# Products of bf16 zeros on TensorE in three stages of an encoder layer, and seven value copies two items later

## The chip, the cores and the metric

The kernel runs on one Trainium2 chip as one program on 8 cores. The cores do not talk to one another: each works on its own 174 tokens and repeats what it needs of the other tokens. The time is device microseconds of the slowest core of one execution. Below, PE is TensorE (PEld its weight loads), DVE VectorE, ACT ScalarE, POOL GpSimd, SP SyncE (the engine that issues the DMAs here). PEclk in a row is the granted clock of TensorE; in this kernel it stands at one of two levels, 0.50 (1.2 GHz) and 1.00 (2.4 GHz), and a value between the two is a mean over a stretch.

## The reference

One layer of an encoder on two sequences (16 meta tokens, and 256 or 1024 tokens), width 1024. A joint input projection feeds two groups of heads: a bidirectional RWKV-7 recurrence (8 heads of 64) and a differential attention (4 heads). Their outputs go through one output projection, then a SwiGLU part follows. Cut to what matters here:

```python
def encoder_layer(x, p, lambda_init):
    n = rms_norm(x, p['ln1_g'])
    proj = n @ p['w_in']
    rkv = centred_conv(proj[..., :3 * RWKV_WIDTH], p['conv_rkv'])
    ya = rwkv7_mixer(n, r, k, v, p)                 # r, k, v: thirds of rkv
    yb = diff_attention(qd, kd, vd, p, lambda_init) # qd, kd, vd: the rest of proj
    x = x + jnp.concatenate([ya, yb], axis=-1) @ p['w_out']
    n2 = rms_norm(x, p['ln2_g'])
    return x + (jax.nn.silu(n2 @ p['w_gate']) * (n2 @ p['w_up'])) @ p['w_down']

def step(S, inp):                                   # inside rwkv7_mixer, both directions
    rt, wt, kt, vt, at, bt = inp
    sa = jnp.einsum('bhij,bhj->bhi', S, at)
    S = S * wt[:, :, None, :] + sa[..., None] * bt[:, :, None, :] + vt[..., None] * kt[:, :, None, :]
    return S, jnp.einsum('bhij,bhj->bhi', S, rt)

def partial_rope(x):                                # inside diff_attention, on q and k
    return jnp.concatenate([x1 * cos - x2 * sin, x2 * cos + x1 * sin, rest], axis=-1)
```

## The kernel before

The program runs through five stages, one after the other on every core. Times are those of the slowest core, core 7.

`project` (0 to 303 us): RMS norm, input projection, convolution.

`recurrence_operands` (303 to 456 us) makes the operands of the recurrence in two blocks.

- *The rate stage* (303 to 388 us) works on 12 items (`NI`), each the 128 rows of a head pair by a third of the grid (406 columns): gates and decays through small bf16 products (L1139), then, in its late half, on each item a chain of inverse (ACT L1217), decay (ACT L1223) and growth (ACT L1228) with VectorE's products around them (L1266 and others, `rate_rn`). In the same loop ScalarE copies transposed value tiles out of PSUM (`keep_late_v`, L1193, `rate_v_turn<-rate_own_ps`); these are seven, one per item from item 0. TensorE makes the transposed tile (L1169) after the bonus and gate products, alternating between two banks `own_ps`, and waits for the copy of two earlier. SyncE stores the copied tiles to DRAM for the chain.
- *The products stage* (388 to 456 us) walks 21 slots (`SLOTS`; a slot is a chunk of the sequence in scan order; the last six, 15 to 20, are the core's own, from `FWD0` on). For a slot, GpSimd places the right operands (semaphores `a_placed`, `si_made`), TensorE multiplies (L1370, `slot_inner_ps`; eight products of 128x128; for own slots also L1375, `slot_with_r_ps`), VectorE masks the result (L1433, semaphore `masked`), ScalarE copies (`bk_copied`), SyncE stores the slot's left block to DRAM (`left_scratch`). PSUM is used again after four slots for n < 15, after two for the own slots.

`attention` (456 to 628 us): sums of squares of q and k on TensorE (`square_sums`), then rotary products (`rope`, L748 and the line behind it, f32, 128x348 into `att_scores_ps`), for which GpSimd and VectorE make the operands `att_with_cos` and `att_with_sin`; then scores, softmax and values.

`chunk_chain` (628 to 735 us): the recurrence over the same 21 slots, each waiting for the state of the one before. In a slot, TensorE computes `bst` (L1541, 16 products of 64x64 in two halves q), ScalarE copies it (semaphores `bst_copied`), TensorE computes `u` (L1553), ScalarE copies it (`u_copied`), TensorE computes `s` (L1567), and VectorE adds the decayed state that GpSimd made and hands on the next state (`state_in`, L1692; at slots 2, 5, 8, 11 and 14, the `BREAKS`, through L1676 or L1683, with a cap that can cut the state there). Own slots issue two more groups of products, y1 (L1547, into the bank `y1_ps`, named `chain_y_ps` in rows) and y2. SyncE loads each slot's left block (512 KB, `early_room<-left_scratch`) and turned values ahead, into rings that are free again when the slot that used them has made its `s`. Behind slot 20 the passes are joined, normalised and go into the attention output products.

`feed_forward` (735 to 908 us): 704 and 352 products of 128x128 by 174 columns, TensorE throughout.

A PSUM bank holds 512 f32 of each partition. `Ctx(nc, "all")` is the space that lives for the whole program.

Of the kernel before, what the change touches and what calls it, by code (L numbers as in the profile page):

```python
# [28 lines left out]
P = 128  # L29
# [136 lines left out]
def paired_pass(nc, out, lhsT, both, high, start, stop):  # L166

    w = high.shape[-1]
    lh, ll = lhsT
    nc.tensor.matmul(out[:, 0:2 * w], lh, both, start=start, stop=False)  # L170
    return nc.tensor.matmul(out[:, 0:w], ll, high, start=False, stop=stop)


def project(nc, g):
# [443 lines left out]
def attention(nc, g):  # L618
# [16 lines left out]
    with Ctx(nc, "att") as c:  # L635
# [77 lines left out]
        with nc.Block() as block:  # L713
# [20 lines left out]
            def _(pe):  # L734
# [15 lines left out]
                    mm(out, g.const("swap"), width(with_sin, i), start=False, stop=True).then_inc(roped, 1)  # L750
                for i in range(NI):
                    square_sums(i)
                for i in range(NI):
                    rope(i)

# [286 lines left out]
def recurrence_operands(nc, g):  # L1042
# [10 lines left out]
    with Ctx(nc, "ops") as c:  # L1053
# [6 lines left out]
        with Ctx(nc, "rate") as e:  # L1060
# [32 lines left out]
            with nc.Block() as block:  # L1093
# [17 lines left out]

                @block.gpsimd
                def _(pool):
                    nc.gpsimd.tensor_copy(k_own[:, :, :], g.k[:, :, own]).then_inc(k_kept, 1)

                    nc.gpsimd.memset(g.r_ops[:, :, :, CH:PADDED], 0.0)
# [69 lines left out]
                def _(act):  # L1186
# [42 lines left out]
                    for i in range(NI + 1):  # L1229
                        if i < NI:  # L1230
                            invert(i)
                            decays(i)
                            if V_ON_DVE + i < len(PAIRS):
                                keep_late_v(V_ON_DVE + i)
                        if i:
                            grows(i - 1)
                    nc.scalar.activation(g.total[:, :, :].rearrange("p s f -> p f s"),
# [72 lines left out]
        with Ctx(nc, "slot") as e:  # L1310
# [28 lines left out]
            with nc.Block() as block:  # L1339
# [15 lines left out]
                def _(pe):  # L1355
                    mm = nc.tensor.matmul
                    for n in range(SLOTS):
                        pe.wait_ge(a_placed, n + 1)
                        pe.wait_ge(si_made, n + 1)
                        back = 4 if n < FWD0 else 2  # L1360
                        if n >= back:
                            pe.wait_ge(masked, 2 * (n - back + 1))
                            pe.wait_ge(bk_copied, n - back + 1)
                        for f in range(FT):
                            if n % SC == 0:
                                pe.wait_ge(a_grown, grown_for(n, f))
                                if n or f >= GROWN_EARLY:
                                    pe.wait_ge(k_grown, grown_for(n, f) - GROWN_EARLY)
                            for h in range(2):
                                last = mm(banks(n)[h][:, f * P:(f + 1) * P], pair(n, f, h), right_of[n % RING][HALVES[h], f, :, :].rearrange("p k t -> p (k t)"),  # L1370
                                          start=True, stop=True)
# [74 lines left out]
def chunk_chain(nc, g):  # L1446
# [7 lines left out]
    with Ctx(nc, "chain") as c:  # L1454
# [33 lines left out]
        with nc.Block() as block:  # L1488
# [22 lines left out]
            def _(pe):  # L1511
# [20 lines left out]
                for n in range(SLOTS):  # L1532
# [4 lines left out]
                    for q in range(2):  # L1537
# [5 lines left out]
                        if own >= 0:  # L1543
                            if own and q == 0:
                                pe.wait_ge(y1_copied, own)
                            for f, h in HEADS_OF[q]:
                                last = mm(y1_ps[HALVES[h], f * HD:(f + 1) * HD], g.r_ops[HALVES[h], own, f, :], x(HALVES[h], n, h, f),  # L1547
                                          start=True, stop=True)
                            last.then_inc(y1_done, 1)
                    for q in range(2):  # L1550
                        pe.wait_ge(bst_copied[q], n + 1)
                        for f, h in HEADS_OF[q]:
                            last = mm(u_ps[q][HALVES[h], at(f)], g.tri[HALVES[h], n, f, :], bst[HALVES[h], f, :], start=True, stop=True)  # L1553
                        last.then_inc(u_done[q], 1)
                    if n == SLOTS - 1:

                        pe.wait_ge(y_added, RSLOTS - 1)
# [3 lines left out]
                    for q in range(2):  # L1561
# [4 lines left out]
                        for f, h in HEADS_OF[q]:  # L1566
                            last = mm(s_ps[q][HALVES[h], at(f)], bk[s][:, h, f, :], x(every, n, h, f), start=True, stop=True)  # L1567
                        last.then_inc(s_done[q], 1)
                    if own >= 0:
                        if own:  # L1570
                            pe.wait_ge(y_added, own)
# [312 lines left out]
def encoder(nc, g):  # L1884
# [7 lines left out]
    with Ctx(nc, "all") as whole:  # L1892
        g.par, g.small = whole.sb("par", (P, NPAR)), whole.sb("small", (P, NSMALL))
        g.dirsel = whole.sb("dirsel", (P, SLOTS))
        with Ctx(nc, "rwkv") as kept:
            g.hidg = kept.sb("hidg", (P, 2, OWN))
            g.total = kept.sb("total", (P, SLOTS, FT))
# [123 lines left out]
```

## Time and profile before

| what | value |
|---|---|
| runs shown | 910.06 and 980.26 us, median 945.16 |
| profiled execution | 910.45 us (span of core 7: 908.7 us) |
| spans of the eight cores in it | 892.8 (core 2) to 908.7 us (core 7) |
| mean granted clock of the cores | 0.839 to 0.857 |
| TensorE busy | 750.6 us, 83% of the span |
| its weight loads | 664.9 us |
| VectorE busy | 491.8 us, 54% |
| ScalarE busy | 290.4 us, 32% |
| GpSimd busy | 280.8 us, 31% |

The share of busy time is a mean over stages with different limits: TensorE is busy nearly without a break in `project` and `feed_forward`, and with gaps in the three stages between. The chain that ended last runs back through the feed-forward products only, so what precedes them is read stage by stage, from the idle time ahead of an instruction and what ended it.

### The profile page before, as it was taken

How to read it: one execution, taken by the hardware profiler on the slowest of the kernel's cores; microseconds unless marked ns; L12 is line 12 of the kernel's file. 1: busy time of each engine (PE TensorE's matmuls, PEld its weight loads, DVE VectorE, ACT ScalarE, POOL GpSimd, SP SyncE). 2: the span in 40 equal slices, each digit the busy share in tenths (PEclk: the TensorE clock that was granted, in tenths of full speed). 3: DMA queues.
4: the chain of work that ended last, by engine and by line, in shares of the span. 5: the costliest groups of instructions: out<-in, count | busy, mean ns of one | idle time of the engine just before them, and what ended most of it. 6: DMA issues, size and time to landing. Idle time of an engine off the chain costs nothing. (4 is left out here: it accounts for less than half of the span.)

```text
span 908.7 us, 15078 instructions; the slowest of 8 cores (892.8 to 908.7 us)
## 1 busy us (share of the span) xinstructions
PE 750.6 (83%) x5874; PEld 664.9 (73%) x5874; DVE 491.8 (54%) x911; ACT 290.4 (32%) x625; POOL 280.8 (31%) x425
## 2 busy tenths in 40 slices
PE   3969999999999598164668565897888999999998
PEld 2969999999999135054625243686667899999998
DVE  5965959687721255897738899745433441111000
ACT  5430112111111277858662233422333432000000
POOL 0000414233200263794136888531333201110000
PEclk9969999999999699576777766755555999999999
DMA  6511242341421401345352000102567346667771
GB/s 181 160 47 47 87 134 81 117 148 51 151 81 46 160 1 46 76 172 200 140 168 81 23 1 0 70 2 61 171 195 257 103 167 215 225 225 218 206 216 45
DMA packets 41393, 108.52 MB, mean 119 GB/s; under 512 B 5123, under 2 KB 17363, under 8 KB 41078
## 3 DMA queue, kind: packets, MB, share of 16 engines
q1 hardware_dynamic: 32610, 99.61, 34.3%
q10 hardware_dynamic: 8712, 7.95, 2.7%
q8 instruction: 47, 0.77, 0.4%
q14 instruction: 24, 0.20, 0.1%
HBM read 85.68 MB, written 21.86 MB: 118 GB/s over the span
## 5 line engine op out<-in xcount | busy, mean ns | idle before, releaser
L161 PE MATMUL proj_bank_ps<-proj_x_parts,proj_wl 128*128 128x352 f32 x480 | 159.2, 332 | 20.6 <-DVE proj_x_parts L556 14.6
L162 PE MATMUL proj_bank_ps<-proj_x_parts,proj_wh 128*128 128x352 f32 x480 | 157.8, 329 | 0.0
L163 PE MATMUL proj_bank_ps<-proj_x_parts,proj_wh 128*128 128x352 f32 x480 | 157.5, 328 | 0.0
L161 PEld LDWEIGHTS proj_bank_ps<-proj_x_parts,proj_wl 128*128 128x128 f32 x480 | 92.5, 193 | 22.5 <-DVE proj_x_parts L556 15.1
L1835 PE MATMUL ffn_bank_ps<-ffn_n,late_w 128*128 128x174 f32 x704 | 104.5, 310 | 0.0
L1835 PEld LDWEIGHTS ffn_bank_ps<-ffn_n,late_w 128*128 128x128 f32 x704 | 104.2, 189 | 0.0
L162 PEld LDWEIGHTS proj_bank_ps<-proj_x_parts,proj_wh 128*128 128x128 f32 x480 | 92.5, 193 | 0.0
L163 PEld LDWEIGHTS proj_bank_ps<-proj_x_parts,proj_wh 128*128 128x128 f32 x480 | 92.5, 193 | 0.0
L341 ACT CAST proj_wh<-proj_w 128x1024 fp32r<-128x1024 f32 x32 | 33.1, 1046 | 155.2 <-DVE proj_w L444 61.9
L428 POOL TENSOR_TENSOR proj_left<-proj_raw,proj_taps 128x348 f32<-128x348 f32 (+1 forms) x28 | 23.2, 829 | 182.1 <-DVE proj_raw L472 125.4
L1636 POOL TENSOR_TENSOR chain_kept<-early_room,rwkv_total 64x128 f32<-64x128 f32 x84 | 33.4, 397 | 84.6 <-DVE early_room L1692 33.0
L1370 PE MATMUL slot_inner_ps<-slot_right,ops_a_kd 64*128 64x128 f32 x224 | 23.4, 361 | 36.9 <-POOL slot_right L1410 21.4
L1846 PE MATMUL ffn_bank_ps<-ffn_h,late_w 128*128 128x174 f32 x352 | 52.3, 310 | 0.6 <-DVE ffn_h L1867 0.6
L1846 PEld LDWEIGHTS ffn_bank_ps<-ffn_h,late_w 128*128 128x128 f32 x352 | 52.1, 189 | 0.8 <-issue 0.8
L1799 POOL TENSOR_TENSOR ffn_silu_rms<-ffn_silu,ffn_rstd 128x174 f32<-128x174 f32 x22 | 12.2, 552 | 121.4 <-ACT ffn_silu L1789 121.4
L1370 PEld LDWEIGHTS slot_inner_ps<-slot_right,ops_a_kd 64*128 64x128 f32 x224 | 19.9, 255 | 40.0 <-POOL slot_right L1409 28.6
L449 DVE TENSOR_TENSOR proj_wl<-proj_w,proj_wh 128x1024 fp32r<-128x1024 f32 x32 | 41.2, 1288 | 7.3 <-ACT proj_wh L341 7.3
L711 POOL TENSOR_TENSOR att_inv<-att_inv,att_tmp 128x31 f32<-128x31 f32 (+15 forms) x62 | 36.2, 583 | 4.8
L709 POOL TENSOR_TENSOR att_tmp<-early_room,att_inv 128x31 f32<-128x31 f32 (+15 forms) x62 | 35.9, 579 | 4.8
L1541 PE MATMUL chain_bst_ps<-early_room 128*64 128x64 f32 x336 | 25.0, 306 | 13.6 <-DVE early_room L1676 5.3
L1789 ACT ACTIVATE ffn_silu<-ffn_gate 128x174 f32<-128x174 f32 x22 | 7.7, 349 | 89.1 <-DVE ffn_gate L1864 89.1
L773 PE MATMUL att_turn_ps<-all_small,att_room 87*116 87x87 f32 x72 | 10.7, 320 | 29.2 <-DVE att_room L992 29.2
(321 smaller groups left out, 1495.0 us busy)
## 6 DMA issues: line engine op xcount, KB each, us to landing
proj_w<-in_w_in SPq DMA_DIRECT2D x24, 512.0 KB, 3.5
late_w<-in_w_gate SPq DMA_DIRECT2D x22, 512.0 KB, 4.8
late_w<-in_w_up SPq DMA_DIRECT2D x22, 512.0 KB, 4.9
left_scratch<-slot_left SPq DMA_DIRECT2D x21, 512.0 KB, 2.6
early_room<-left_scratch SPq DMA_DIRECT2D x21, 512.0 KB, 3.8
late_w<-in_w_down SPq DMA_DIRECT2D x16, 512.0 KB, 4.7
late_w<-in_w_out SPq DMA_DIRECT2D x8, 512.0 KB, 5.0
prep_k<-in_x SPq DMA_DIRECT2D x6, 528.0 KB, 8.0
```

Source lines behind the costliest of these rows:

```text
L161: nc.tensor.matmul(out, ll, rh, start=start, stop=False)
L162: nc.tensor.matmul(out, lh, rl, start=False, stop=False)
L163: return nc.tensor.matmul(out, lh, rh, start=False, stop=stop)
L341: nc.scalar.copy(wh[p % PARTS][:, :, :], w[p % W_RING][:, :, :]).then_inc(cut_high, 1)
L449: tt(wl[p % PARTS][:, :, :], w[p % W_RING][:, :, :], wh[p % PARTS][:, :, :].bitcast(F32), ALU.subtract).then_inc(cut_low, 1)
L709: chained(eng.tensor_tensor(part, diag[:, grp, j + 1:BLK, j].unsqueeze(2).to_broadcast(shape), inv[:, grp, j, 0:cols].unsqueeze(1).to_broa ...
L711: chained(eng.tensor_tensor(under, under, part, ALU.add))
L1370: last = mm(banks(n)[h][:, f * P:(f + 1) * P], pair(n, f, h), right_of[n % RING][HALVES[h], f, :, :].rearrange("p k t -> p (k t)"), start= ...
L1541: last = mm(bst_ps[q][HALVES[h], at(f)], ak[s][:, h, f, :], x(every, n, h, f), start=True, stop=True)
L1636: last = nc.gpsimd.tensor_tensor(kept[rows, group[q], :], x(rows, n, h, group[q]), wide(g.total[rows, n, group[q]], 2, (64, GR, HD)), ALU. ...
L1835: last = mm(up_bank(b)[:, 0:OWN], w(i, k), n2[:, k, :], start=k == 0, stop=k == KT - 1)
L1846: last = mm(banks[m][:, 0:OWN], w(i, k), h[:, lo + k, :], start=lo + k == 0, stop=lo + k == FFT - 1)
```

## The change

A tile of zeros, `g.blank` (128x512, bf16), is added to the space that lives throughout; GpSimd sets it in the rate stage, ahead of its copy of the own keys. A new function `keep_busy` issues one product on TensorE: 128 of its columns as weights, all 512 as the moving side, into a PSUM bank whose content nobody reads before the next real product overwrites it. It is called at three places:

- in `attention`, eight times between `square_sums` and `rope`;
- in the products stage, once in each of the 21 slots, behind the wait for the bank and ahead of the waits for the right operands, which are moved behind it;
- in `chunk_chain`, in the 15 slots ahead of the own ones: behind bst, behind u, and (except in the last of them) behind s, 44 in all, into the bank that the own slots use for y1.

That makes 73 products. Apart from it, ScalarE's seven late value copies are issued with items 2 to 8 of the loop in place of items 0 to 6.

```diff
--- before.py
+++ after.py
@@ -169,6 +169,10 @@
     lh, ll = lhsT
     nc.tensor.matmul(out[:, 0:2 * w], lh, both, start=start, stop=False)
     return nc.tensor.matmul(out[:, 0:w], ll, high, start=False, stop=stop)
+
+
+def keep_busy(nc, g, bank):
+    nc.tensor.matmul(bank[:, 0:512], g.blank[:, 0:P], g.blank[:, :], start=True, stop=True)
 
 
 def project(nc, g):
@@ -750,6 +754,8 @@
                     mm(out, g.const("swap"), width(with_sin, i), start=False, stop=True).then_inc(roped, 1)
                 for i in range(NI):
                     square_sums(i)
+                for _n in range(8):
+                    keep_busy(nc, g, turn_ps[:, 0:512])
                 for i in range(NI):
                     rope(i)
 
@@ -1111,6 +1117,7 @@
 
                 @block.gpsimd
                 def _(pool):
+                    nc.gpsimd.memset(g.blank[:, :], 0.0)
                     nc.gpsimd.tensor_copy(k_own[:, :, :], g.k[:, :, own]).then_inc(k_kept, 1)
 
                     nc.gpsimd.memset(g.r_ops[:, :, :, CH:PADDED], 0.0)
@@ -1230,8 +1237,8 @@
                         if i < NI:
                             invert(i)
                             decays(i)
-                            if V_ON_DVE + i < len(PAIRS):
-                                keep_late_v(V_ON_DVE + i)
+                            if V_ON_DVE <= V_ON_DVE + i - 2 < len(PAIRS):
+                                keep_late_v(V_ON_DVE + i - 2)
                         if i:
                             grows(i - 1)
                     nc.scalar.activation(g.total[:, :, :].rearrange("p s f -> p f s"),
@@ -1355,12 +1362,13 @@
                 def _(pe):
                     mm = nc.tensor.matmul
                     for n in range(SLOTS):
-                        pe.wait_ge(a_placed, n + 1)
-                        pe.wait_ge(si_made, n + 1)
                         back = 4 if n < FWD0 else 2
                         if n >= back:
                             pe.wait_ge(masked, 2 * (n - back + 1))
                             pe.wait_ge(bk_copied, n - back + 1)
+                        keep_busy(nc, g, banks(n)[0])
+                        pe.wait_ge(a_placed, n + 1)
+                        pe.wait_ge(si_made, n + 1)
                         for f in range(FT):
                             if n % SC == 0:
                                 pe.wait_ge(a_grown, grown_for(n, f))
@@ -1547,11 +1555,15 @@
                                 last = mm(y1_ps[HALVES[h], f * HD:(f + 1) * HD], g.r_ops[HALVES[h], own, f, :], x(HALVES[h], n, h, f),
                                           start=True, stop=True)
                             last.then_inc(y1_done, 1)
+                    if own < 0:
+                        keep_busy(nc, g, y1_ps)
                     for q in range(2):
                         pe.wait_ge(bst_copied[q], n + 1)
                         for f, h in HEADS_OF[q]:
                             last = mm(u_ps[q][HALVES[h], at(f)], g.tri[HALVES[h], n, f, :], bst[HALVES[h], f, :], start=True, stop=True)
                         last.then_inc(u_done[q], 1)
+                    if own < 0:
+                        keep_busy(nc, g, y1_ps)
                     if n == SLOTS - 1:
 
                         pe.wait_ge(y_added, RSLOTS - 1)
@@ -1566,6 +1578,8 @@
                         for f, h in HEADS_OF[q]:
                             last = mm(s_ps[q][HALVES[h], at(f)], bk[s][:, h, f, :], x(every, n, h, f), start=True, stop=True)
                         last.then_inc(s_done[q], 1)
+                    if own < -1:
+                        keep_busy(nc, g, y1_ps)
                     if own >= 0:
                         if own:
                             pe.wait_ge(y_added, own)
@@ -1892,6 +1906,7 @@
     with Ctx(nc, "all") as whole:
         g.par, g.small = whole.sb("par", (P, NPAR)), whole.sb("small", (P, NSMALL))
         g.dirsel = whole.sb("dirsel", (P, SLOTS))
+        g.blank = whole.sb("blank", (P, 512), BF16)
         with Ctx(nc, "rwkv") as kept:
             g.hidg = kept.sb("hidg", (P, 2, OWN))
             g.total = kept.sb("total", (P, SLOTS, FT))
```

ScalarE in the late half of the rate stage. `rate_rn` is the inverse, `rate_before` the decay, `prep_k<-rate_incl` the growth, `rate_v_turn` the value copy. Before:

```order
L1217 ACTIVATE rate_rn<-rate_rn 128x406
L1223 ACTIVATE rate_before<-ops_sg 128x406
L1193 COPY rate_v_turn<-rate_own_ps 128x4x2x64
L1217 ACTIVATE rate_rn<-rate_rn 128x406
L1223 ACTIVATE rate_before<-ops_sg 128x406
L1193 COPY rate_v_turn<-rate_own_ps 128x4x2x64
L1228 ACTIVATE prep_k<-rate_incl 128x406
```

ScalarE at the same place of the changed program:

```order
L1224 ACTIVATE rate_rn<-rate_rn 128x406
L1230 ACTIVATE rate_before<-ops_sg 128x406
L1224 ACTIVATE rate_rn<-rate_rn 128x406
L1230 ACTIVATE rate_before<-ops_sg 128x406
L1235 ACTIVATE prep_k<-rate_incl 128x406
L1224 ACTIVATE rate_rn<-rate_rn 128x406
L1230 ACTIVATE rate_before<-ops_sg 128x406
L1200 COPY rate_v_turn<-rate_own_ps 128x4x2x64
```

The first copy stood behind item 0's inverse and decay; now five activations more, of items 1 and 2 and item 0's growth, stand ahead of it.

TensorE at the start of the chain, before (`bst0` and `bst1`, `u0` and `u1`, `s0` and `s1` are the two halves of a slot's products):

```order
L1510 UNCONDITIONAL_BRANCH
L1541 MATMUL chain_bst0_ps<-early_room 64x64 x4
L1541 MATMUL chain_bst1_ps<-early_room 64x64 x4
L1553 MATMUL chain_u0_ps<-chain_bst,solved_tri 64x64 x4
L1553 MATMUL chain_u1_ps<-chain_bst,solved_tri 64x64 x4
L1567 MATMUL chain_s0_ps<-early_room 64x64 x4
L1567 MATMUL chain_s1_ps<-early_room 64x64 x4
```

TensorE at the same place of the changed program (`chain_y1_ps<-all_blank` is a product of zeros):

```order
L1518 UNCONDITIONAL_BRANCH
L1549 MATMUL chain_bst0_ps<-early_room 64x64 x4
L1549 MATMUL chain_bst1_ps<-early_room 64x64 x4
L175 MATMUL chain_y1_ps<-all_blank 128x512
L1563 MATMUL chain_u0_ps<-chain_bst,solved_tri 64x64 x4
L1563 MATMUL chain_u1_ps<-chain_bst,solved_tri 64x64 x4
L175 MATMUL chain_y1_ps<-all_blank 128x512
L1579 MATMUL chain_s0_ps<-early_room 64x64 x4
L1579 MATMUL chain_s1_ps<-early_room 64x64 x4
L175 MATMUL chain_y1_ps<-all_blank 128x512
```

Behind each of a slot's three groups now stands one product of zeros, ahead of the next group and its wait.

## Rows read from the trace of the kernel before

**Rows 1.** Windows of core 7: stretch and length in us; busy time, counts; clock; DMA.

```profile
core 7: us, PE busy (x) PEld busy (x) DVE busy (x) ACT busy (x) POOL busy (x), PEclk, DMA share, GB/s
478.00:501.00 23.00, 20.10 (x64) 12.66 (x64) 20.03 (x38) 5.09 (x16) 15.71 (x22) 0.81 0.19 76
628.00:698.00 70.00, 57.02 (x768) 47.88 (x768) 28.45 (x92) 24.84 (x95) 25.48 (x64) 0.50 0.65 203
698.00:720.00 22.00, 19.59 (x469) 17.14 (x469) 8.50 (x26) 9.90 (x38) 7.90 (x20) 0.92 0.49 165
735.00:909.00 174.00, 168.54 (x1136) 168.04 (x1136) 22.84 (x70) 15.07 (x35) 12.15 (x22) 1.00 0.64 198
```

**Rows 2.** Timeline, core 7, TensorE: start, length, instruction, count, [idle before, releaser].

```profile
685.82 1.23 PE L1541 MATMUL chain_bst_ps<-early_room 128*64 128x64 f32 x16 [0.29 <-DVE early_room L1692]
686.98 1.13 PE L1553 MATMUL chain_u_ps<-chain_bst,solved_tri 64*64 64x64 f32 x16
688.30 1.25 PE L1567 MATMUL chain_s_ps<-early_room 128*64 128x64 f32 x16 [0.20 <-ACT early_room L1612]
689.78 1.22 PE L1541 MATMUL chain_bst_ps<-early_room 128*64 128x64 f32 x16 [0.23 <-DVE early_room L1692]
```

**Rows 3.** Timeline, core 6, TensorE, the chain at the high level.

```profile
622.67 0.98 PE L1541 MATMUL chain_bst_ps<-early_room 128*64 128x64 f32 x16 [0.29 <-DVE early_room L1692]
623.59 0.88 PE L1553 MATMUL chain_u_ps<-chain_bst,solved_tri 64*64 64x64 f32 x16
624.66 1.01 PE L1567 MATMUL chain_s_ps<-early_room 128*64 128x64 f32 x16 [0.20 <-ACT early_room L1612]
625.90 0.98 PE L1541 MATMUL chain_bst_ps<-early_room 128*64 128x64 f32 x16 [0.23 <-DVE early_room L1692]
...
630.91 0.45 PE L1541 MATMUL chain_bst_ps<-early_room 128*64 128x64 f32 x8 [1.02 <-DVE early_room L1676]
```

**Rows 4.** Windows of core 6 across its chain, columns as in rows 1.

```profile
622.50:632.50 10.00, 7.08 (x132) 5.22 (x134) 4.65 (x15) 4.36 (x17) 4.74 (x12) 1.00 0.64 205
632.50:687.00 54.50, 45.16 (x612) 37.91 (x614) 20.84 (x68) 19.61 (x75) 19.00 (x48) 0.50 0.63 212
687.00:720.00 33.00, 29.98 (x565) 26.96 (x562) 12.98 (x41) 16.39 (x53) 7.90 (x20) 1.00 0.33 109
```

**Rows 5.** Timeline, core 2, TensorE, the first two own slots of the chain.

```profile
679.10 0.69 PE L1541 MATMUL chain_bst_ps<-early_room 128*64 128x64 f32 x8 [1.00 <-DVE early_room L1683]
...
684.68 0.40 PE L1541 MATMUL chain_bst_ps<-early_room 128*64 128x64 f32 x8
685.01 0.45 PE L1547 MATMUL chain_y_ps<-early_room,solved_r_ops 64*64 64x64 f32 x8
...
688.42 0.40 PE L1541 MATMUL chain_bst_ps<-early_room 128*64 128x64 f32 x8
```

**Rows 6.** Timeline, core 7, TensorE, bf16 products of 406 columns in the rate stage.

```profile
305.51 0.52 PE L1139 MATMUL rate_z_ps<-prep_ind,prep_bias 6*128 6x406 bf16 x1
...
342.92 0.34 PE L1139 MATMUL rate_a_ps<-prep_ind,prep_bias 6*128 6x406 bf16 x1
```

**Rows 7.** Timeline, core 7, ScalarE and VectorE, late half of the rate stage.

```profile
361.86 0.59 ACT L1193 COPY rate_v_turn<-rate_own_ps 128x512 f32<-128x512 f32 x1 [3.56 <-PE rate_own_ps L1169]
...
362.92 0.64 DVE L1266 SCALAR_TENSOR_TENSOR rate_rn<-prep_k,rate_fixed,rate_rn 128x406 f32<-128x406 f32 x1 [3.77 <-ACT rate_rn L1217]
...
381.01 1.42 DVE L1266 SCALAR_TENSOR_TENSOR rate_rn<-prep_k,rate_fixed,rate_rn 128x406 f32<-128x406 f32 x1
```

**Rows 8.** Timeline, core 7, VectorE, own slots of the products stage.

```profile
432.98 0.41 DVE L1433 TENSOR_TENSOR solved_tri<-slot_inner_ps,all_small 64x256 f32<-64x256 f32 x1 [3.25 <-PE slot_with_r_ps L1375]
...
446.44 0.41 DVE L1433 TENSOR_TENSOR solved_tri<-slot_inner_ps,all_small 64x256 f32<-64x256 f32 x1 [1.16 <-PE slot_with_r_ps L1375]
...
451.89 0.42 DVE L1433 TENSOR_TENSOR solved_tri<-slot_inner_ps,all_small 64x256 f32<-64x256 f32 x1 [2.40 <-PE slot_with_r_ps L1375]
```

**Rows 9.** Timeline, core 7, TensorE, the first rotary product.

```profile
480.52 1.53 PE L748 MATMUL att_scores_ps<-att_with_cos,all_small 128*128 128x348 f32 x2 [4.94 <-POOL att_with_cos L926]
```

**Rows 10.** DMA issues, core 7, 660 to 700 us: tensors, queue, KB each, us to landing.

```profile
early_room<-left_scratch SPq DMA_DIRECT2D x9, 512.0 KB, 3.9
```

## The prediction

> **What bounds the kernel now.** I read the stages first: the busy time of each engine by stage on the slowest core [rows 1]. From 735 us on, TensorE is busy for 168.5 of 174 us at a granted clock of 1.00 (2.4 GHz): the feed-forward part is TensorE at its upper level, and nothing in the change touches it, so whatever is gained or lost ahead of it moves the end by as much. The chain, 628 to 720 us, is different. It is a loop through four engines (TensorE's bst, ScalarE's copy, TensorE's u, ScalarE's copy, TensorE's s, VectorE's sum, next slot), TensorE shows 57 of 70 us busy, and yet the granted clock is 0.50 (1.2 GHz) for the whole stretch. It rises only in the last six slots, which issue two more groups of products each (0.92 in 698 to 720).
>
> Next comes the timeline of TensorE in the chain. On core 7 at the low level one slot lasts 689.78 - 685.82 = 3.96 us: 1.16 from bst to u, 1.32 from u to s, 1.48 from s to the next bst [rows 2]. Core 6 ran the same code at the high level for ten microseconds [rows 4], and there a slot lasts 625.90 - 622.67 = 3.23 us: 0.92, 1.07 and 1.24 [rows 3]. So the clock is worth 0.73 us a slot, and there are 15 such slots. The reader should also see how core 6 lost the level: it stood at 1.00 through slots whose longest idle was 0.29 us and fell after the slot with the 1.02 us wait before the second half of bst (every third slot has one); from 687 us on, where slots carry 80 matmul records instead of 48, it held 1.00 to the end of the chain [rows 4].
>
> Third, the late half of the rate stage. ScalarE stands still for 3.56 us at 361.86 ahead of the first late value copy, because TensorE has the bonus and gate products in front of that transposition; VectorE then has its own 3.77 us hole and works through items 1 to 11 from 362.92 to 381.01, 1.81 us each [rows 7].
>
> **The change part by part.** *One product of zeros.* The trace of before has no 128x512 bf16 product; nearest are the bf16 products of 406 columns: 0.52 us at the low level, 0.34 at the high one [rows 6]. The difference, 0.18, is near 406 columns at 1.2 less 406 at 2.4 GHz (0.17), so the stream is 0.34 or 0.17 and some 0.17 us is fill that the next product can overlap. For 512 columns that makes 0.43 to 0.60 us (low) and 0.21 to 0.39 us (high); I take the middles, 0.51 and 0.30. The Trainium skill (TensorE: Matmul & The Clock Gate, "Back-to-back issue gap") gives 427 and 216 ns for 512 columns, my lower ends; by it the forecast below would be about 1 us lower, an estimate.
>
> *Chain: 44 zero products, three a slot in slots 0 to 13, two in slot 14.* At the high level eight bst records take 685.01 - 684.68 = 0.33 us [rows 5], so 16 take 0.66. With 0.30 behind them TensorE is free after 0.96, against 0.92 from bst to u; 0.96 against 1.07 from u to s fits; from s to bst, with ScalarE's second copy between the halves of s, I reckon 1.2 against 1.24. Cost: 0 to 0.2, taken 0.08 a slot, gain 0.73 - 0.08 = 0.65. At the low level there is no room: no idle is listed before u, 0.20 before s, 0.23 to 0.29 before bst [rows 2], so a slot grows by 0.51 + 0.31 + 0.25 = 1.07, to 5.03 us. Does the level rise? No run shows it with zeros. The nearest row is the own slots: on core 2 the first own slot starts at the low level and lasts 5.58 us, the next 3.74, and the level stays [rows 5]. The zeros give a slot three more pieces of work, much as the two further groups do in the own slots; I take it that the level rises within some 1.3 slots and holds. Sum: 1.3 x 1.07 - 13.7 x 0.65 = -7.5 us. The first own slot then starts high, 5.58 - 3.74 = 1.8 us, and core 7's second, partly low in 698 to 720, perhaps 0.5: -2.3. Chain: -9.8 us, between -13 (free zeros, 15 x 0.73 + 2.3) and +16 (level stays low, 15 x 1.07).
>
> Quicker slots ask for transfers sooner. A left block of 512 KB lands 3.9 us after its issue [rows 10]; it is issued when the slot three earlier has made its s, which leaves three slots of 3.2 less 2 us, over 7 us, so no slot should wait for one.
>
> *Late value copies two items on.* ScalarE's seven copies stay, but five activations (two each of inverse and decay, one grow; about 0.44 us apart) now stand ahead of the copy for which ScalarE waited: 2.2 us of work go into the 3.56 us hole. When that copy ends, item 3 is next instead of item 1: two items of 1.81 us are done, less what the other copies, now spread to item 8, cost against VectorE's pace. Gain between 2.2 and 3.6, taken 3.0; VectorE, continuous in the second half, sets the pace after. TensorE's later transpositions wait for these copies, and nobody waits for TensorE there; SyncE's stores of v are read a stage later.
>
> *Products stage: 21 zero products.* Each stands behind the wait for the bank and ahead of the wait for its operands. Slots 0 to 14 use a ring of four banks, so one product's delay hides behind ScalarE's three slots between. Slots 15 to 20 reuse a bank after two: there the zeros lie between ScalarE's copy and VectorE's masks. VectorE waits for TensorE at three of these six [rows 8], at the others it is still busy: 3 x 0.30 to 3 x 0.51 = 0.9 to 1.5 us, at most 6 x 0.51 = 3.1. If the level rises there, part of those waits (3.25, 1.16 and 2.40) goes. Taken: +0.7, between -4 and +3.1.
>
> *Ahead of the rotary products: eight zeros.* TensorE waits 4.94 us there for GpSimd [rows 9]; 8 x 0.30 to 8 x 0.51 = 2.4 to 4.1 us fit. The clock of the stretch behind that wait, 478 to 501 us, is 0.81 [rows 1]: 38% of 23 us, 8.7, were low, and at the high level they would be half as long, so at most 4.4 us are to be had. But the zeros leave the last of the wait empty, and VectorE is busy 20 of those 23 us, so it would soon be the one waited for. Taken -0.6, between 0 and -4.4. *GpSimd's memset* falls into a wait for the first scan; without that cover it would cost about half a microsecond.
>
> **Sum.** Against the profiled execution's own 910.45 us (span 908.7, 1.75 around it): -9.8 - 3.0 + 0.7 - 0.6 = -12.7, so 897.7 us. The shown median, 945.16, is of two runs, 910.06 and 980.26; the profiled execution is like the lower, and the forecast is for such executions.
>
> **The rivals.** *The level stays low* (other side, slower). For it: the chain's TensorE is busy 57 of 70 us and that did not lift it [rows 1]; zeros may not count as the own slots' data do. The Trainium skill's page on TensorE ("HAM oscillation — how this bites in real kernels") ties the fall of the clock to long idle gaps between bursts; the trace does not bear that out alone, since the chain's idles are near 1 us or less and the level is low. By that rule gaps this short cost no clock and filling them buys none. Price: chain +15.8, products +2.5, rate -3.0: 925 us. It turns to a loss once fewer than some 60% of the slots are high: 1.07 against 0.65 a slot. Against it: own slots do rise with more work. Chance 0.13.
>
> *The level flickers.* It falls after each third slot's wait, as on core 6, so one slot in three runs low: 10 x 0.65 against 5 x 1.07 is -1.2, own slots -1.0, the rest -2.9: 905 us. For it: that fall on core 6 [rows 3, 4]; against it: there the slot had no zeros. Chance 0.17.
>
> *The products stage and rotary products rise as well.* Chain -11, rate -3.3, products -4, rotary -1.7: 890.5 us. For it: three VectorE waits of 6.8 us in all [rows 8]; against it: long waits for ScalarE remain between slots. Chance 0.15. My forecast has 0.55.
>
> **Numbers.** 2% of 910.45 is 18.2 us, about what a measurement of this kernel tells from no change: faster means below 892.2, slower above 928.7. Faster: two thirds of the last rival (0.10) and a tenth of the forecast (0.06), 0.16. Slower: a third of the low rival and a mishap, 0.06. Same: 0.78. The range 889 to 913 holds the forecast, the flicker and most of the last rival, and leaves out the low one and tails; the forecast's own range is 893 to 903.
>
> **What would show it.** Granted clock in the chain: over 0.90 from its second slot; 0.50 or 0.6 to 0.8 would prove the rivals. Slot to slot 3.2 to 3.35 us away from the third slots; zeros of about 0.39 us (high) with idle still ahead of u. ScalarE's wait at the first late copy down to 1 to 1.5 us, VectorE's last item 3 us earlier. VectorE's three waits in the own product slots within 1.5 us of before in sum. The feed-forward part unchanged at 174 us; a wait there, or for a left block in the chain, would make the sum wrong, and so would a high level that costs more than 0.2 us a slot in zeros.

## The result, and the profile after

The changed kernel takes 0.9944 of the time of before, with an interval of 0.9929 to 0.9960: of some 911 us, 5.1 us less (3.6 to 6.5). The forecast was 12.7 us less. Ratios here leave out executions in which the cores of a die ran at a lower clock and the time was some per cent longer. The profiled execution took 905.14 us (span 903.4).

From the page after, the span, and busy time and share of each engine:

```profile
span 903.4 us, 15225 instructions; the slowest of 8 cores (893.0 to 903.4 us)
...
PE 761.8 (84%) x5947; PEld 654.9 (73%) x5947; DVE 491.1 (54%) x911; ACT 290.3 (32%) x625; POOL 281.1 (31%) x426
```

TensorE is busy 11 us longer than before, and the kernel is shorter all the same.

The same windows of core 7 as in [rows 1]:

```profile
478.00:501.00 23.00, 20.19 (x65) 11.47 (x65) 14.95 (x29) 11.00 (x29) 17.36 (x19) 0.93 0.23 96
628.00:698.00 70.00, 57.60 (x896) 37.67 (x898) 29.87 (x97) 26.93 (x103) 27.41 (x68) 0.94 0.70 213
698.00:720.00 22.00, 20.23 (x455) 17.96 (x455) 8.13 (x25) 8.90 (x35) 6.32 (x16) 1.00 0.45 134
735.00:909.00 174.00, 163.93 (x1107) 163.43 (x1105) 20.75 (x62) 14.00 (x32) 12.21 (x22) 0.99 0.62 195
```

The clock of the chain went from 0.50 to 0.94 on core 7. The rise on which the forecast hung came, though the level did not hold throughout, and yet the gain of the whole is less than half of the forecast. The timeline of TensorE in the chain shows why (core 7; a plain slot and the start of the next, the slot behind the first break, then the first own slot and the start of the second):

```profile
634.51 0.98 PE L1549 MATMUL chain_bst_ps<-early_room 128*64 128x64 f32 x16 [0.30 <-DVE early_room L1706]
635.42 0.39 PE L175 MATMUL chain_y_ps<-all_blank 128*128 128x512 bf16 x1
635.74 0.68 PE L1563 MATMUL chain_u_ps<-chain_bst,solved_tri 64*64 64x64 f32 x16
636.36 0.39 PE L175 MATMUL chain_y_ps<-all_blank 128*128 128x512 bf16 x1
636.82 1.01 PE L1579 MATMUL chain_s_ps<-early_room 128*64 128x64 f32 x16
637.76 0.39 PE L175 MATMUL chain_y_ps<-all_blank 128*128 128x512 bf16 x1
638.08 0.96 PE L1549 MATMUL chain_bst_ps<-early_room 128*64 128x64 f32 x16
...
641.92 0.45 PE L1549 MATMUL chain_bst_ps<-early_room 128*64 128x64 f32 x8 [0.22 <-DVE early_room L1690]
643.31 0.45 PE L1549 MATMUL chain_bst_ps<-early_room 128*64 128x64 f32 x8 [0.93 <-DVE early_room L1690]
643.69 0.61 PE L175 MATMUL chain_y_ps<-all_blank 128*128 128x512 bf16 x1
...
691.02 0.45 PE L1549 MATMUL chain_bst_ps<-early_room 128*64 128x64 f32 x8 [1.00 <-DVE early_room L1697]
...
692.36 0.45 PE L1549 MATMUL chain_bst_ps<-early_room 128*64 128x64 f32 x8 [0.50 <-DVE early_room L1697]
...
695.39 0.44 PE L1549 MATMUL chain_bst_ps<-early_room 128*64 128x64 f32 x8
```

A slot at the high level takes 638.08 - 634.51 = 3.57 us, not the 3.23 of [rows 3] plus 0.08. From bst to u it is 1.23 us where it was 0.92; from u to s 1.08 (1.07 before) and from s to bst 1.26 (1.24). So the zeros behind u and s are nearly free, and the one behind bst is paid in full: u starts 0.32 us after it. And at 643.69 the zero takes 0.61 us in place of 0.39: the level is 1.2 GHz again, after the 0.93 us wait at the break.

For all eight cores, from the starts of instructions in each trace (late half: VectorE's first to last inverse product; products: first slot product to first sums of squares; rotary: first sums of squares to last rotary product; slots 0 to 14: first bst to first y1; own: first y1 to last bst), medians in us:

| kernel | late half | products | rotary | slots 0 to 14 | own slots | ratio to before (interval) |
|---|---|---|---|---|---|---|
| before | 23.1 | 70.6 | 38.7 | 65.3 | 21.2 | 1 |
| the change | 20.1 | 74.1 | 38.2 | 62.4 | 20.4 | 0.9944 (0.9929 to 0.9960) |
| copies alone | 20.1 | 69.8 | 38.9 | 65.8 | 20.6 | 0.9975 (0.9950 to 1.0000) |
| chain zeros alone | 23.6 | 70.0 | 38.2 | 63.2 | 20.7 | 0.9971 (0.9949 to 0.9993) |
| products zeros alone | 23.0 | 71.5 | 38.8 | 65.2 | 21.0 | 1.0019 (0.9999 to 1.0038) |
| change without products zeros | 20.1 | 70.3 | 38.7 | 61.7 | 20.8 | 0.9933 (0.9907 to 0.9959) |
| the same, zeros behind u and s only | 20.9 | 70.1 | 38.4 | 58.5 | 20.8 | 0.9868 (0.9805 to 0.9931) |
| the same, and zeros at the breaks | 20.8 | 69.9 | 38.4 | 56.5 | 20.5 | 0.9841 (0.9795 to 0.9887) |

The products stage of the changed kernel reads 74.1 us, and most of the difference from 70.6 goes with one long VectorE product. This is the product, both of whose inputs lie in SBUF, on core 7 and then on core 0:

```profile
409.74 5.60 DVE L1433 TENSOR_TENSOR ops_a_kd<-ops_a_kd,prep_k 128x406 f32<-128x406 f32 x1
...
400.43 1.29 DVE L1433 TENSOR_TENSOR ops_a_kd<-ops_a_kd,prep_k 128x406 f32<-128x406 f32 x1
```

And GpSimd on core 7 over the same stretch, its first and its last two rows:

```profile
409.39 0.97 POOL L1421 TENSOR_TENSOR ops_a_kd<-ops_a_kd,prep_k 128x406 f32<-128x406 f32 x1
...
414.28 0.61 POOL L1418 TENSOR_TENSOR slot_right<-all_small,rwkv_total 128x256 f32<-128x256 f32 x1
420.71 0.38 POOL L1417 COPY slot_right<-ops_sg 128x232 f32<-128x232 f32 x1 [5.81 <-PE slot_with_r_ps L1378]
```

On core 0 the product takes 1.29 us. On core 7 it began inside a GpSimd product; GpSimd went on without a gap, nine instructions with that one, until 414.89, and VectorE's product ended only 0.45 us later. That long form came on 5 of 8 cores in this trace, on 2 of 8 before, and it adds some 4 us to the stage. In the middle, cores without it take 70.3 us here (70.3, 70.3 and 72.3) and 70.5 before.

### The profile page after: what moved, and what is told of

Its sections match the earlier page's. It is cut to its first block and busy times, and to the rows that moved or that the text cites. A ratio compares the mean times of both kernels' runs of the same rounds, so it can differ in the third digit from the quotient of the medians.

```text
span 903.4 us, 15225 instructions; the slowest of 8 cores (893.0 to 903.4 us)
## 1 busy us (share of the span) xinstructions
PE 761.8 (84%) x5947; PEld 654.9 (73%) x5947; DVE 491.1 (54%) x911; ACT 290.3 (32%) x625; POOL 281.1 (31%) x426
## 5 line engine op out<-in xcount | busy, mean ns | idle before, releaser
L161 PE MATMUL proj_bank_ps<-proj_x_parts,proj_wl 128*128 128x352 f32 x480 | 159.5, 332 | 20.8 <-DVE proj_x_parts L560 14.8
L1706 DVE TENSOR_TENSOR early_room<-chain_s_ps,chain_kept 64x128 f32<-64x128 f32 x56 | 16.1, 288 | 30.8 <-PE chain_s_ps L1579 17.6
L1881 DVE TENSOR_TENSOR ffn_h<-ffn_silu_rms,ffn_bank_ps 128x174 f32<-128x174 f32 x22 | 7.4, 337 | 46.4 <-PE ffn_bank_ps L1849 44.4
L432 POOL TENSOR_TENSOR proj_right<-proj_raw,proj_taps 128x348 f32<-128x348 f32 (+1 forms) x28 | 32.3, 1153 | 0.0
```

The costliest lines, as they stand in the source:

```text
L161: nc.tensor.matmul(out, ll, rh, start=start, stop=False)
L432: nc.gpsimd.tensor_tensor(groups(t[:, 0:n * OWN], n), from_raw[:, :, at:at + OWN], wide(taps[:, m, at, lo:lo + n], 2, (P, n, OWN)), ALU.mu ...
L1706: last = tt(to(rows, h), part_of(s_ps[q])[rows], kept[rows, fs, :], ALU.add)
```

## The experiments

**Each part alone.** Four kernels: the kernel before with the copies moved; with the 44 chain zeros; with the 21 products zeros and the moved waits; and the change without the latter. Core of the last one's edit against the change:

```diff
+                        pe.wait_ge(a_placed, n + 1)
+                        pe.wait_ge(si_made, n + 1)
                         back = 4 if n < FWD0 else 2
...
-                        keep_busy(nc, g, banks(n)[0])
-                        pe.wait_ge(a_placed, n + 1)
-                        pe.wait_ge(si_made, n + 1)
```

> The kernel before with the late value copies moved alone (items 2 to 8), no product of zeros. Theory A (this part works as forecast): ScalarE's wait at the first late copy falls by some 2.5 us on each core, the late half of the rate stage (first to last VectorE product on an item) by 3.0 us, and the whole kernel by 3 us, a ratio of 0.997. Rival B (what the copies give is taken back by the products stage behind it): the late half is 3 us shorter, but the first sums of squares of the attention start no earlier; ratio 1.000.

> The kernel before with the 44 chain products of zeros alone. Theory A (the zero behind bst is paid in full): a slot without a break takes 3.55 us at the high level, the 15 slots some 62 us against 65, and the own slots 20.4 against 21; with both, the kernel is 4 us shorter, ratio 0.996. Rival B (the chain alone gives the forecast 9 to 10 us, and other parts of the change spoil it): ratio 0.990 and 15 slots in 57 us. Rival C (the level is lost at each break without the other zeros): ratio 1.000.

> The kernel before with the 21 zeros of the products stage alone (and the moved waits). Theory A (this part costs more than the 0.7 us of the forecast): the stage from its first product to the first sums of squares takes 73 to 74 us in the middle of the cores against 70.6, and the kernel is 3 us longer, ratio 1.003. Rival B (the stage is longer in the changed kernel for another reason, such as the late copies ahead of it): 70.6 us as before, and ratio 1.000 to 1.001.

> The change without its products-stage zeros: late copies, rotary zeros and chain zeros stay. Theory A: the changed kernel's 0.9944 less 3 us, so some 8 us shorter than before, ratio 0.991. Rival B (these zeros are as good as free): 0.9944 as with them.

Measured: 0.9975, 0.9971, 1.0019 and 0.9933. The copies come out as theory A: the late half is 3.0 us shorter, and the products stage behind it takes none of it back. The chain is near its theory A (63.2 us for slots 0 to 14; rival B had 57). The other two decide nothing: the products stage with its zeros takes 71.5 us, between theory A's 73 and rival B's 70.6, and 0.9933 lies nearer to rival B's 0.9944 than to theory A's 0.991, with both inside the interval.

In us of 911: copies -2.3, chain -2.6, products zeros +1.7, all but those -6.1. The parts add: -2.3 - 2.6 + 1.7 is -3.2, and with the rotary zeros' 0.4 us (below) -3.6, at the small end of the 3.6 to 6.5 us of the whole (each part has an interval of some 2 us either way). There is no sign that one part spoils another; the chain itself gives about a quarter of its forecast of 9.8 us.

**Which chain zero costs, and what the break costs.** Of the change without products zeros, one kernel drops the zeros behind bst; the next also adds two zeros between the halves of bst in slots 3, 6, 9 and 12 (the added lines below):

```diff
                         last.then_inc(bst_done[q], 1)
+                        if q == 0 and own < 0 and n - 1 in BREAKS:
+                            for _z in range(2):
+                                keep_busy(nc, g, y1_ps)
...
-                    if own < 0:
-                        keep_busy(nc, g, y1_ps)
                     for q in range(2):
                         pe.wait_ge(bst_copied[q], n + 1)
```

> The change without its products-stage zeros and without the chain zero behind bst: per slot only those behind u and behind s stay (29 in the chain). Theory A (the zero behind bst is paid in full, 0.31 us a slot, because TensorE goes from bst to u without a gap, and the two others are free; the level holds with two): a slot without a break takes 3.25 us at the high level, the 15 slots some 57.5 us against 61.7 with three, and the ratio to before is 0.989, against 0.9933. Rival B (two zeros hold the level less well than three): slots at 4.0 us return, 61 to 64 us for the 15 slots, ratio 0.993 to 0.996. Rival C (the 0.31 us were not the zero behind bst): 61.7 us, 0.993.

> As the run with zeros behind u and s alone, and in the four slots behind a break (ahead of the own ones) two zeros more between the halves of bst, where TensorE waits 0.93 to 1.02 us. Theory A (the level falls at the breaks, and these zeros hold it; at the high level two take 0.64 us and fit the wait): granted clock 1.00 from the second slot to the end of the chain on nearly all cores, the 15 slots in 56 to 57 us, ratio 0.988 or less. Rival B (the fall has nothing to do with the break's wait): the clock of the chain as without them, the 15 slots no shorter, ratio equal to that run.

Without the zero behind bst, slots 0 to 14 take 58.5 us, 3.2 less: near theory A's 57.5, and outside what rivals B and C had, though the ratio's wide interval alone does not tell them apart. The timeline of core 3 in that kernel, around a break:

```profile
646.11 0.45 PE L1548 MATMUL chain_bst_ps<-early_room 128*64 128x64 f32 x8 [0.28 <-DVE early_room L1687]
647.58 0.45 PE L1548 MATMUL chain_bst_ps<-early_room 128*64 128x64 f32 x8 [1.02 <-DVE early_room L1687]
...
649.10 1.20 PE L1576 MATMUL chain_s_ps<-early_room 128*64 128x64 f32 x16
650.22 0.61 PE L175 MATMUL chain_y_ps<-all_blank 128*128 128x512 bf16 x1
650.76 1.12 PE L1548 MATMUL chain_bst_ps<-early_room 128*64 128x64 f32 x16
```

The wait of 1.02 us, and 1.5 us later s takes 1.20 us in place of 0.95 and the zero 0.61 in place of 0.39: the low level. With two zeros in that wait (core 3 of the next kernel; a plain slot, then a break, then the window of its 15 slots with the columns of [rows 1]):

```profile
634.07 0.98 PE L1548 MATMUL chain_bst_ps<-early_room 128*64 128x64 f32 x16
634.98 0.88 PE L1563 MATMUL chain_u_ps<-chain_bst,solved_tri 64*64 64x64 f32 x16
635.80 0.39 PE L175 MATMUL chain_y_ps<-all_blank 128*128 128x512 bf16 x1
636.12 0.95 PE L1579 MATMUL chain_s_ps<-early_room 128*64 128x64 f32 x16
637.00 0.39 PE L175 MATMUL chain_y_ps<-all_blank 128*128 128x512 bf16 x1
637.35 0.98 PE L1548 MATMUL chain_bst_ps<-early_room 128*64 128x64 f32 x16
...
641.34 0.61 PE L175 MATMUL chain_y_ps<-all_blank 128*128 128x512 bf16 x2
642.42 0.45 PE L1548 MATMUL chain_bst_ps<-early_room 128*64 128x64 f32 x8 [0.48 <-DVE early_room L1690]
```

```profile
629.80:686.00 56.20, 50.49 (x759) 32.82 (x760) 26.63 (x84) 23.60 (x90) 23.96 (x61) 0.97 0.72 223
```

A slot takes 637.35 - 634.07 = 3.28 us, 0.29 less than with three zeros, and the two zeros at the break fit with 0.48 us to spare. Slots 0 to 14 last 56.4 to 56.6 us on every core, and the ratio is 0.9841 (0.9795 to 0.9887), as theory A had it. This version beats both kernels, and its interval lies below that of the change.

**The change itself with zeros at the breaks.** This takes the two terms apart the other way round.

> The whole change (three zeros a slot, the products-stage zeros too) and two zeros more in each of the four slots behind a break. Theory A (the missing part of the chain's gain has two terms, 0.31 us a slot for the zero behind bst and some 0.4 us at each break where the level falls): the 15 slots take 56.5 + 15 x 0.31 = 61 us on all cores at a clock of 1.00, ratio 0.992. Rival B (the breaks cost nothing when three zeros stand in a slot): 62.5 us in the middle as with the change itself, ratio 0.9944.

Slots 0 to 14 take 60.7 us (60.5 to 61.3 on the eight cores), ratio 0.9921 (0.9894 to 0.9948), as theory A had it. So the breaks were worth 62.4 - 60.7 = 1.7 us, and the zeros behind bst 60.7 - 56.5 = 4.2, which is 14 or 15 times 0.29. The granted clock says the same. In slots 0 to 14 of the change it fell, once up, 14 times on the eight cores, every time within 0.9 us of the end of a break's wait of 0.93 or 1.02 us; with zeros at the breaks too, in this kernel and in the one with two zeros a slot, it did not fall once there.

**Zeros at the breaks alone.**

> The change without its products-stage zeros and without all 44 chain zeros; in their place two zeros between the halves of bst in each of the four slots behind a break (8 in the chain). Theory A (the level needs work in every slot; the break's wait alone is not what keeps it low): the chain stays low on most cores and the 15 slots take 64 to 66 us as before. Rival B (only the break's 1 us wait costs the level, so filling it is enough): 57 us or less on cores that enter the chain at the high level, and 1.00 held there.

Neither theory holds whole in its one execution: slots 0 to 14 take 56.8 to 64.6 us, in the middle 60.9. Core 0 of that kernel holds the high level without any zero in its plain slots (3.23 us each, as in [rows 3]), and then loses it at a break although the wait was filled; core 2, in windows, stays low for long:

```profile
618.01 0.98 PE L1548 MATMUL chain_bst_ps<-early_room 128*64 128x64 f32 x16 [0.29 <-DVE early_room L1702]
...
621.24 0.98 PE L1548 MATMUL chain_bst_ps<-early_room 128*64 128x64 f32 x16 [0.23 <-DVE early_room L1702]
...
648.24 0.58 PE L1548 MATMUL chain_bst_ps<-early_room 128*64 128x64 f32 x8 [0.48 <-DVE early_room L1686]
648.76 1.12 PE L1563 MATMUL chain_u_ps<-chain_bst,solved_tri 64*64 64x64 f32 x16
```

```profile
646.00:656.00 10.00, 8.41 (x107) 6.57 (x106) 4.56 (x14) 3.15 (x12) 3.17 (x8) 0.50 0.62 193
656.00:666.00 10.00, 8.28 (x105) 6.68 (x106) 4.19 (x15) 3.41 (x13) 4.00 (x11) 0.50 0.61 186
```

So filling the breaks helps a core that is high to stay there: core 0 stayed for 31 us of its chain, where no core of before did for much more than 10. But six of the eight cores came up only some 25 us or more behind the start of their chain; with zeros in the plain slots every core came up within 7 us.

**Which of the products zeros cost.** Zeros in slots 15 to 20 alone, and in slots 0 to 14 alone (the waits moved in all 21):

> The kernel before with zeros in the products stage alone, and only in the six own slots (15 to 20). Theory A (these lie between ScalarE's copy and VectorE's masks, as the bank comes free only two slots later): cores without a long VectorE product take 71.3 us in the stage against 70.2, as with all 21. Rival B (the cost comes from the zeros of the first 15 slots): 70.2 us. On the 5.6 us form of one VectorE product behind GpSimd's: on no more than one or two of eight cores, if the early zeros are what brings it.

> The kernel before with zeros in the products stage alone, and only in slots 0 to 14. Theory A (a bank comes free four slots later there, and the zeros hide): 70.2 us on cores without a long VectorE product. Rival B: 71 us or more. On the 5.6 us form of one VectorE product: on three or more of eight cores if the early zeros bring it, on one or two if it is luck.

On cores without the long VectorE product the stage took 70.9 us with the own zeros and 70.3 with the early ones, against 70.5 before (71.2 with all 21). That favours theory A, but the differences are near the spread between cores (69.3 to 70.9 before). The long product came on 3 of 8 cores with the own zeros alone, and these are issued only after it (from 426 us on, the product starts at 402 or 403); so the zeros can't be its cause there. With the early zeros alone it came on 2 of 8. Over all traces it came on 15 of 40 cores with products zeros and on 9 of 64 without. What decides it stays open.

**A wait in the rate stage.** To the best version, five zeros are added in TensorE's 3.05 us wait ahead of the second pair of value transpositions:

```diff
+                        if p == 2:
+                            for _z in range(5):
+                                keep_busy(nc, g, tail_ps[0][:, 0:512])
```

(with waits that order them behind the tile of zeros and the bank's readers).

> As the run with zeros behind u and s and in the break slots, and five zeros more in the rate stage, in TensorE's 3.05 us wait ahead of the second pair of value transpositions (five take 2.7 us at the low level). Theory A (on some cores the bonus and gate products behind that wait run low and delay ScalarE's first late copy by 4 us): the late half takes 20.0 us on all eight cores instead of 23.6 or 20.8 on some, the chain stays at 56.5 us, ratio 0.982 to 0.985. Rival B (the low level there has another cause than that wait): two or three of eight cores still at 23.6 us.

The reason was in the trace of the change. Its TensorE on core 0 and then on core 7, the wait and one gate product behind it, and ScalarE's first late copy on the same two cores:

```profile
348.84 1.97 PE L1176 MATMUL rate_own_ps<-all_small,rate_v 128*128 128x128 f32 x8 [3.05 <-DVE rate_v_turn L1284]
...
353.72 0.56 PE L1189 MATMUL rate_sum_ps<-rwkv_hidg,rate_gate 32*128 32x174 f32 x2
...
354.63 1.97 PE L1176 MATMUL rate_own_ps<-all_small,rate_v 128*128 128x128 f32 x8 [3.05 <-DVE rate_v_turn L1284]
...
361.18 0.95 PE L1189 MATMUL rate_sum_ps<-rwkv_hidg,rate_gate 32*128 32x174 f32 x2
```

```profile
356.87 0.59 ACT L1200 COPY rate_v_turn<-rate_own_ps 128x512 f32<-128x512 f32 x1 [0.99 <-PE rate_own_ps L1176]
...
366.72 0.59 ACT L1200 COPY rate_v_turn<-rate_own_ps 128x512 f32<-128x512 f32 x1 [5.05 <-PE rate_own_ps L1176]
```

Behind the wait both run low (1.97 us for eight transpositions). Core 0 comes back before the gate products, core 7 does not, and its copy waits 5.05 us. With the five zeros (core 3):

```profile
350.37 1.24 PE L175 MATMUL rate_z_ps<-all_blank 128*128 128x512 bf16 x5
353.58 1.25 PE L1182 MATMUL rate_own_ps<-all_small,rate_v 128*128 128x128 f32 x8 [1.97 <-DVE rate_v_turn L1290]
...
356.25 0.56 PE L1195 MATMUL rate_sum_ps<-rwkv_hidg,rate_gate 32*128 32x174 f32 x2
```

The late half takes 20.1 us on all eight cores (20.0 to 23.7 in the kernels above with the copies moved), as theory A had it. The kernel without the five zeros had none at 23.7 in its trace either, but five of eight at 20.8 to 21.0. The wait is not the whole cause: on core 3 of the change, the other core at 23.7 us, the level was low from 344 us on, ahead of it. The whole reads 0.9855 (0.9820 to 0.9891), not told apart from 0.9841, so no gain in time is shown.

## Why the prediction was right or wrong

**The level in the chain: right.** All eight cores rose to the high level 3.2 to 6.4 us behind the start of the chain, at most about the 1.3 slots of 5.03 us of the forecast, and the mean clock of slots 0 to 14 is 0.89 to 0.94 (0.50 to 0.61 before); so the first rival falls. The Trainium skill (TensorE: Matmul & The Clock Gate, "HAM oscillation — how this bites in real kernels") ties the fall to long gaps; by that rule filling gaps of 0.2 to 1 us would have bought nothing, and here the level fell after waits of 0.93 and 1.02 us and zeros in such waits held it. On the gaps of this chain the measurement decides against the rule.

**The price of the chain's zeros: wrong, and this is the step that failed.** The prediction put bst at twice 0.33 = 0.66 us, so that a zero behind it would be done 0.96 us after bst's start, against 0.92. In the trace the 16 bst products of a slot take 0.91 us until the zero starts, and u, which had followed bst without an idle gap, starts 0.32 later. The sign that it had set itself, idle still ahead of u, is not in the trace. The rows of before had said so: bst 622.67, u 623.59, with no wait listed ahead of u [rows 3]; for the low level the prediction used just that reading, and charged the zero in full. A slot's cost is 3.57 - 3.23 = 0.34 us, not 0.08, and 0.29 of it is that one zero: 4.2 us over the slots. The eight-product rows of the own slots [rows 5] were the wrong rows to scale, since there y1 stands between the halves; in a plain slot the second half starts 0.53 us behind the first (634.51 and 635.04 above), not 0.33.

**The level holds through the breaks: wrong in part.** The forecast let it rise once and hold, and gave the flicker a chance of 0.17. It fell at 14 of the 32 breaks in slots 0 to 14 (on core 7 at the first); the runs put that at 1.7 us. That the whole came out at that rival's 905 us is luck: the larger part of what is missing is the price of the zero behind bst, which the rival did not have. Together: slots 0 to 14 were to give 7.5 us and gave 2.9; 4.2 + 1.7 is 5.9, more than the 4.6 that are missing, so the rise itself was worth a little more than I reckoned (56.5 against 65.3 us with both mended, -8.8).

**The own slots: mis-sized.** Forecast -2.3, measured -0.8 in the middle. On core 7 the first of them runs at the high level throughout and still takes 695.39 - 691.02 = 4.37 us, not 3.74: ahead of its second half of bst it waits another 0.50 us. The second term, core 7's half microsecond, is no gain of the other cores.

**Late copies: right.** -3.0 forecast, 23.1 to 20.1 us measured, and 0.9975 by themselves. ScalarE's wait fell to about 1 us on the cores whose gate products ran high; that some do not was missed. Over all traces the copies give the same at each: 23.0 to 20.1 us where these products run high, about 24.2 to 20.9 where a part of them does, 27.0 to 23.7 where none does. Core 7, which the forecast read, had them high before and low in the change, so its own late half went from 23.1 to 23.7 us.

**Products stage: within its bounds, the sign not clear of noise.** +0.7 forecast; +1.7 us alone, with an interval from -0.1 to 3.5. VectorE's three waits of [rows 8] were to stay within 1.5 us in sum. On core 7 they number five now and sum to 7.8 us against 6.8, which is within that.

**Rotary: right.** From the first sums of squares to the last rotary product, the 56 cores with the eight zeros average 38.2 us and the 48 without them 38.6: -0.4 against -0.6. TensorE's wait there went from 4.94 [rows 9] to 1.99 us on core 7, and the zeros take 1.89 us:

```profile
482.74 1.89 PE L175 MATMUL att_turn_ps<-all_blank 128*128 128x512 bf16 x8
486.62 1.50 PE L752 MATMUL att_scores_ps<-att_with_cos,all_small 128*128 128x348 f32 x2 [1.99 <-POOL att_with_cos L932]
```

The feed-forward part kept its length (161.5 us from its first gate or up product on, before and after), so what the stages ahead gained reached the end.

## What to carry to other kernels

Filler on a chain through several engines belongs where TensorE waits for another engine: here, behind a group that its next group followed without a gap, the filler was paid in full. Which places these are can be read from the idle time ahead of each group; the rows of before listed none ahead of u at either level. Fill the longest wait of the loop too, since the level was lost there, and judge a clock change by slot time, not by the clock alone: 0.94 granted in slots 0 to 14 came with 2.9 us of the 7.5 forecast there.

## What the runs showed of the hardware

- The same program on eight cores differs by some 4 us at each of two places, and the luck differs from core to core: the late half takes 20 to 23.7 us, by the level at which the gate products run; the products stage 70 or 74 us, by the long VectorE product. A third place lies ahead of them, and no experiment touches it: in the trace of the change the late half starts at 351.5 to 354.1 us on six cores and at 357.9 and 358.9 on cores 5 and 7, where the clock was low until 318 and 319 us and not until 309 to 312. These two were the slowest cores. The slowest core sets the time, so taking such a lottery away should be worth more than its mean on one core; no run shows that yet, as the five zeros took the first one away without a gain clear of noise.
- A VectorE product with both inputs in SBUF that takes 1.29 us on one core took 5.60 on another, until a run of nine GpSimd instructions had ended. It came on 24 of 104 cores over all traces, on the same instruction each time, and each time it ended 0.44 us behind the end of such a run of nine. The Trainium skill (SBUF — State Buffer, "Who interferes with whom") says that a VectorE instruction with two SBUF inputs contends with a GpSimd instruction that reads SBUF. The timing in these traces agrees, and here VectorE was held up for the rest of a whole run of them.
- A product of 128x512 bf16 zeros takes 0.39 us at the high level and 0.61 at the low one, and what follows without a gap starts 0.32 and 0.54 us after it; five in a row took 1.24 us, 0.21 more for each.
